# An earlier norm, small operations moved to ScalarE and one-hot tables merged in a woven trunk kernel

### Which function is being tuned?

```python
for l in range(2):
    h = rmsnorm(x); p = h @ w_in
    x += concat(ssd(p), gated_delta(p), gla(p), dsa(p)) @ w_out
    x += cross_attention(rmsnorm(x), rmsnorm(mem))
    h = rmsnorm(x); q = h @ w_query               # 8 heads, two halves of 64
    s = einsum(q, sub_keys)                       # 2 x 128 scores per head and frame
    s1, i1 = top_k(s[0], 16); s2, i2 = top_k(s[1], 16)
    top, pos = top_k(s1[:, None] + s2[None], 16)  # of 256 candidates
    e = i1[pos // 16] * 128 + i2[pos % 16]        # expert numbers
    gate = softmax(top)
    x += sum_k gate_k * gelu(u_tab[e_k] . h) * v_tab[e_k]
```

### What was edited?

- The first norm of a half writes its scratch into `tm` instead of `y`; the wait for the placed h moves into `gdn`, ahead of its first write to `y`.
- In `select`, the casts of indices and places, the negated maximum and the gate's scaling run on ScalarE; each one-hot step is one VectorE instruction of 512 elements instead of two of 256. h of the second tile is placed after eight steps, by the same rule as before.
- The bound on gelu's argument is a Relu on ScalarE ahead of the Exp, instead of a maximum on VectorE.
- `weave`: the streams take turns in going first, credit may be saved for three turns instead of two, PE's credit beside the experts is 0.55 instead of 0.50, and the assumed cost of a VectorE instruction is changed.

```diff
-        return {"pe": 0.0, "act": 0.22 + n / 1300.0, "dve": 0.07 + n / 900.0}[self.engine]
+        return {"pe": 0.0, "act": 0.22 + n / 1300.0, "dve": 0.13 + n / 960.0}[self.engine]
...
-        return c + 0.06
+        return c
...
-        if phase_free:
-            yield K.att.issued("act", ("h placed", 1), phase_free)
-            act.wait_ge(K.att.act_done, K.att.mark("act", ("h placed", 1), phase_free))
...
+        if before:
+            yield K.att.issued("act", ("h placed", 1), before)
+            dve.wait_ge(K.att.act_done, K.att.mark("act", ("h placed", 1), before))
         yield S.issued("act", "gdn sigmoid")
...
+        def finish(n):
+            c, hd = STEPS[n]
+            yield S.issued("dve", ("rden", n))
+            act.wait_ge(S.dve_done, S.mark("dve", ("rden", n)))
+            yield a.inc(nc.scalar.activation(K.region("gate", 2, P)[:, tile_of(c) % 2, hd * PK:(hd + 1) * PK], ex, ACT.Copy, scale=rden), ("gate", n))
+            E.label(tile_of(c), hd)
...
+            yield a.inc(nc.scalar.activation(if1, i1, ACT.Copy))
...
+            yield a.link(nc.scalar.activation(negm, top[:, 0:1], ACT.Copy, scale=-1.0))
...
+            yield a.inc(nc.scalar.activation(pf, pab, ACT.Copy), ("floats", n))
...
-            for a_ in range(2):
-                yield v.inc(nc.vector.tensor_tensor(hot[:, a_], bc(pf[:, a_, :], 2, PK), bc(iota, 1, PK), ALU.is_equal), n=256)
-            v.own()
-            for a_ in range(2):
-                yield v.inc(nc.vector.tensor_tensor(hot[:, a_], hot[:, a_], bc(if1[:, a_, :], 1, PK), ALU.mult), n=256)
-            v.own()
+            yield S.issued("act", ("floats", n))
+            dve.wait_ge(S.act_done, S.mark("act", ("floats", n)))
+            yield v.link(nc.vector.tensor_tensor(hot, bc(pf, 3, PK), bc(bc(iota, 1, PK), 1, 2), ALU.is_equal), n=512)
+            yield v.link(nc.vector.tensor_tensor(hot, hot, bc(if1, 2, PK), ALU.mult), n=512)
...
-                    dve.wait_ge(K.z_made, G + 1)
-                    nc.vector.tensor_scalar(z[:, at], z[:, at], LOW / 0.0713548162726, None, ALU.max).then_inc(K.z_done, 1)
...
+                    nc.scalar.activation(z[:, at], z[:, at], ACT.Relu, scale=0.0713548162726, bias=K.con("guard")).then_inc(K.sig_steps, 1)
+                    act.wait_ge(K.sig_steps, 3 * G + 1)
+                    nc.scalar.activation(z[:, at], z[:, at], ACT.Exp, scale=-1.0, bias=K.con("guard")).then_inc(K.sig_steps, 1)
...
-        yield norm_stage(S, "mix ", tiles, y, K.par("mix_g"), None, hT, wide, x_need, PHASES[n - 1] if n else None)
+        yield norm_stage(S, "mix ", tiles, K.region("tm", HT, D), K.par("mix_g"), None, hT, wide, x_need)
...
-CREDIT_BESIDE = {"pe": 0.50, "dve": 0.62, "act": 0.85}
+BURST = 3
+CREDIT_BESIDE = {"pe": 0.55, "dve": 0.62, "act": 0.85}
...
-            pool[e] = min(pool[e] + more, 2 * more)
-            for S, _ in work:
+            pool[e] = min(pool[e] + more, BURST * more)
+            for S, _ in work[::1 if turn % 2 else -1]:
```

More of the change, by code:

```diff
@@ L60 @@
                ("bd_gdn", 256), ("bd_gla", 256), ("bones", 128), ("eps", 1), ("one", 1), ("iota", 16),
-               ("valid", 128)])
+               ("valid", 128), ("guard", 1)])
 RING_U, RING_V, RING_DIAG = 6, 8, 4
@@ L114, in constants @@
     put("valid", np.where((i < 64) & (j >= 64), NEG, 0.0))
+    put("guard", -LOW)
     return c
@@ L138, in __init__ @@
     def __init__(self, nc, dram, marks):
-        self.nc, self.dram, self.marks = nc, dram, marks
+        self.nc, self.dram, self.marks, self.counted = nc, dram, marks, {}
         self.arena = nc.alloc_sbuf_tensor("arena", [P, ARENA], f32)
@@ L247, in also @@
     def also(self, name):
-        self.S.K.marks[self.S.key(self.engine, name)] = self.S.count[self.engine]
+        self.S.K.counted[self.S.key(self.engine, name)] = self.S.count[self.engine]
     def own(self):
@@ L290, in refine, with norm_stage @@
     yield v.link(nc.vector.scalar_tensor_tensor(r, t, 1.5, r, ALU.add, ALU.mult), "refined")
-def norm_stage(S, tag, src, xn, gain, row, dst, banks, x_need, phase_free):
+def norm_stage(S, tag, src, xn, gain, row, dst, banks, x_need):
     K, nc = S.K, S.K.nc
@@ L1010, in head_norm_act, with gdn @@
     yield a.inc(nc.scalar.activation(rinv, rinv, ACT.Exp, scale=-0.5), tag + "root")
-def gdn(S, half, banks):
+def gdn(S, half, banks, before):
     K, nc = S.K, S.K.nc
@@ L1862, in select @@
     i1, if1 = tmp(2, PK).bitcast(u32), tmp(2, PK)
-    pos, pa, pb = (tmp(PK).bitcast(u32) for _ in range(3))
+    pos, pab = tmp(PK).bitcast(u32), tmp(2, PK).bitcast(u32)
     pf, e = tmp(2, PK), tmp(2, PK)
@@ L1892, in scalar, with place @@
         act.wait_ge(M.pe_done, M.mark("pe", ("query", 0), S.phase))
-        for n, (c, hd) in enumerate(STEPS):
[L1894 to L1899, removed]
+        def place(c):
+            t = tile_of(c)
+            if t >= 2:
+                yield E.summed(TILE * (t - 1))
+                act.wait_ge(K.v_free, TILE * (t - 1))
+            yield a.inc(nc.scalar.activation(hb[:, t % 2, :], y[:, c, :], ACT.Copy), ("h placed", c), n=D)
+        def finish(n):
[4 more added lines that the diff above has]
+            E.label(tile_of(c), hd)
+        for n, (c, hd) in enumerate(STEPS):
+            if n == 0 or n == 1 and tile_of(1) < 2:
+                yield from place(n)
             yield S.issued("pe", ("scored", n))
@@ L1906, in scalar @@
             if n:
[L1907 to L1912, removed]
+                yield from finish(n - 1)
+            if n == 8 and tile_of(1) >= 2:
+                yield from place(1)
+            yield S.issued("dve", ("second", n))
+            act.wait_ge(S.dve_done, S.mark("dve", ("second", n)))
+            yield a.inc(nc.scalar.activation(if1, i1, ACT.Copy))
+            yield S.issued("dve", ("best", n))
+            act.wait_ge(S.dve_done, S.mark("dve", ("best", n)))
+            yield a.link(nc.scalar.activation(negm, top[:, 0:1], ACT.Copy, scale=-1.0))
+            yield S.issued("dve", ("top", n))
+            act.wait_ge(S.dve_done, S.mark("dve", ("top", n)))
+            yield a.inc(nc.scalar.activation(ex, top, ACT.Exp, bias=negm, accum_out=den), ("soft", n))
+            yield S.issued("dve", ("places", n))
+            act.wait_ge(S.dve_done, S.mark("dve", ("places", n)))
+            yield a.inc(nc.scalar.activation(pf, pab, ACT.Copy), ("floats", n))
+        yield from finish(15)
     def vector(dve):
@@ L1922, in vector @@
                 dve.wait_ge(S.act_done, S.mark("act", ("soft", n - 1)))
[L1923 to L1926, removed]
+                yield v.inc(nc.vector.reciprocal(rden, den), ("rden", n - 1))
             yield S.issued("act", ("copied", n))
@@ L1939, in vector @@
                 yield v.link(nc.vector.max_index(i1[:, i, 8:16], s1[:, i, 8:16], w1), ("second", n), n=P)
-            yield v.inc(nc.vector.tensor_copy(if1, i1))
             yield v.link(nc.vector.tensor_tensor(cand.rearrange("p (a b) -> p a b", a=PK), bc(s1[:, 0, :], 2, PK), bc(s1[:, 1, :], 1, PK), ALU.add), n=256)
-            yield v.link(nc.vector.max(top[:, 0:8], cand), n=256)
+            yield v.link(nc.vector.max(top[:, 0:8], cand), ("best", n), n=256)
             yield v.inc(nc.vector.max_index(pos[:, 0:8], top[:, 0:8], cand), n=256)
             yield v.link(nc.vector.match_replace(cidx, top[:, 0:8], cand, TAKEN), n=256)
-            yield v.link(nc.vector.max(top[:, 8:16], cidx), n=256)
+            yield v.link(nc.vector.max(top[:, 8:16], cidx), ("top", n), n=256)
             yield v.link(nc.vector.max_index(pos[:, 8:16], top[:, 8:16], cidx), n=256)
[L1947 to L1951, removed]
-            for a_ in range(2):
-                yield v.inc(nc.vector.tensor_tensor(hot[:, a_], bc(pf[:, a_, :], 2, PK), bc(iota, 1, PK), ALU.is_equal), n=256)
-            v.own()
-            for a_ in range(2):
-                yield v.inc(nc.vector.tensor_tensor(hot[:, a_], hot[:, a_], bc(if1[:, a_, :], 1, PK), ALU.mult), n=256)
-            v.own()
+            yield v.inc(nc.vector.tensor_scalar(pab[:, 0, :], pos, 4, None, ALU.logical_shift_right))
+            yield v.inc(nc.vector.tensor_scalar(pab[:, 1, :], pos, 15, None, ALU.bitwise_and), ("places", n))
+            yield S.issued("act", ("floats", n))
+            dve.wait_ge(S.act_done, S.mark("act", ("floats", n)))
+            yield v.link(nc.vector.tensor_tensor(hot, bc(pf, 3, PK), bc(bc(iota, 1, PK), 1, 2), ALU.is_equal), n=512)
+            yield v.link(nc.vector.tensor_tensor(hot, hot, bc(if1, 2, PK), ALU.mult), n=512)
             yield v.link(nc.vector.tensor_reduce(e.rearrange("p a k -> p (a k)"), hot.rearrange("p a k i -> p (a k) i"), AX.X, ALU.add), n=512)
@@ L1962, in vector @@
         dve.wait_ge(S.act_done, S.mark("act", ("soft", 15)))
-        yield v.link(nc.vector.reciprocal(rden, den))
-        yield v.inc(nc.vector.tensor_scalar(K.region("gate", 2, P)[:, tile_of(1) % 2, 7 * PK:8 * PK], ex, rden, None, ALU.mult), ("gate", 15))
-        E.label(tile_of(1), 7)
```

(40 more changed lines are left out.)

### Where does the old version spend its time?

The page is one execution under the profiler, slowest core; times in us unless marked ns, Lnnn a source line. Parts: engine busy times, 40 slices in busy tenths (PEclk is TensorE's granted clock), DMA queues, the critical chain, the costliest instruction groups (busy, mean ns, idle before and its releaser), DMA issues. The chain is left out here.

```text
span 4163.2 us, 38975 instructions
## 1 busy us (share of the span) xinstructions
PE 3349.3 (80%) x10776; PEld 1863.7 (45%) x10776; DVE 2657.6 (64%) x7298; ACT 1002.2 (24%) x3171; POOL 2209.1 (53%) x2052
## 2 busy tenths in 40 slices
PE   7657577899986787799986778789998587877877
PEld 6546333455464533345544643345555463322332
DVE  3451599677654299856576249967766518985554
ACT  2221122233321122222232112222233122222222
POOL 0000377777730077766770027777774006777776
PEclk9867788999986788999996888999999678899999
DMA  3002599999942199999991349999996127999999
GB/s 144 31 20 97 188 375 369 387 410 410 386 177 76 68 364 368 364 396 354 409 382 49 116 159 373 366 376 410 410 397 242 43 69 299 373 368 406 409 407 366
DMA packets 347960, 1188.05 MB, mean 285 GB/s; under 512 B 34528, under 2 KB 75488, under 8 KB 341984
## 3 DMA queue, kind: packets, MB, share of 16 engines
q0 software_dynamic: 294912, 1073.87, 66.9%
q1 hardware_dynamic: 52832, 111.67, 7.4%
HBM read 1183.30 MB, written 2.10 MB: 285 GB/s over the span
## 5 line engine op out<-in xcount | busy, mean ns | idle before, releaser
L2070 POOL DMA_INDIRECT arena<-in_peer_u,arena x1024 | 1080.2, 1055 | 1590.0 <-DVE arena L1924 1272.1
L2098 DVE SCALAR_TENSOR_TENSOR arena<-arena 128x1024 f32<-128x1024 f32 x1024 | 1254.1, 1225 | 571.4 <-DMA arena<-in_peer_u,arena 552.5
L2176 PE MATMUL ps<-arena 128*128 128x512 f32 x2048 | 1156.2, 647 | 323.3 <-ACT arena L2161 264.2
L2078 POOL DMA_INDIRECT arena<-in_peer_v,arena x1024 | 1128.7, 1102 | 348.3 <-issue 252.9
L2180 PE MATMUL ps<-arena 128*128 128x512 f32 x2048 | 1126.2, 632 | 0.0
L2176 PEld LDWEIGHTS ps<-arena 128*128 128x128 f32 x2048 | 378.0, 201 | 798.7 <-ACT arena L2161 461.8
L2180 PEld LDWEIGHTS ps<-arena 128*128 128x128 f32 x2048 | 401.4, 202 | 378.1 <-issue 361.4
L2161 ACT ACTIVATE arena<-arena 128x128 f32<-128x128 f32 x1024 | 384.3, 391 | 374.5 <-DVE arena L2128 338.5
L2151 ACT ACTIVATE arena<-arena 128x4 f32<-128x4 f32 x256 | 52.8, 206 | 1158.1 <-DVE arena L2122 1158.1
L402 PE MATMUL ps<-arena 128*128 128x256 f32 x896 | 245.5, 383 | 1.8 <-DVE arena L431 1.0
L402 PEld LDWEIGHTS ps<-arena 128*128 128x128 f32 x896 | 170.6, 192 | 146.8 <-issue 135.8
(11 more groups left out here) (355 smaller groups left out, 3618.7 us busy)
## 6 DMA issues: line engine op xcount, KB each, us to landing
arena<-in_w_in SPq DMA_DIRECT2D x36, 1024.0 KB, 8.0
arena<-in_w_out SPq DMA_DIRECT2D x16, 1024.0 KB, 7.8
arena<-in_peer_wq SPq DMA_DIRECT2D x16, 1024.0 KB, 5.2
arena<-in_peer_u,arena POOLq DMA_INDIRECT x1024, 6.9
arena<-in_peer_v,arena POOLq DMA_INDIRECT x1024, 7.0
arena<-in_w_in SPq DMA_DIRECT2D x8, 848.0 KB, 6.5
arena<-in_w_in SPq DMA_DIRECT2D x4, 1120.0 KB, 8.1
arena<-in_w_in SPq DMA_DIRECT2D x4, 1040.0 KB, 8.0
```

The lines of the kernel that those rows point to most:

```text
L2070: pool.indirect_dma_start(u[:, g % RING_U, :], None, K.dram["peer_u"], bass.IndirectOffsetOnAxis(idx[:, (g // TILE) % 2, g % TILE:g % TILE ...
L2078: pool.indirect_dma_start(v[:, g % RING_V, :], None, K.dram["peer_v"], bass.IndirectOffsetOnAxis(idx[:, (g // TILE) % 2, g % TILE:g % TILE ...
L2098: nc.vector.scalar_tensor_tensor(u[:, s % RING_U, :], u[:, s % RING_U, :], 1.0, hb[:, (s // TILE) % 2, :], ALU.mult, ALU.mult, accum_out=d ...
L2176: nc.tensor.matmul(K.ps[:, 0, :], diag[:, g % RING_DIAG, :], v[:, g % RING_V, 0:512], start=(g % TILE == 0), stop=(g % TILE == TILE - 1), ...
```

### What were the times without the change?

| what | value |
|---|---|
| median of three runs | 4156.22 us (4144.39 to 4162.04) |
| profiled execution | 4164.49 us, span 4163.2 us |
| busy PE / DVE / ACT / POOL | 3349.3 / 2657.6 / 1002.2 / 2209.1 us |
| HBM read | 1183.30 MB, mean 285 GB/s |
| mean granted TensorE clock | 0.882 |

### What happened to the run time?

Faster: a run takes 7.9% less time than it did.

The changed kernel takes 3833.54 us (median of 4 runs, 3813.04 to 3840.07) against 4159.13 us before (4144.39 to 4163.5): a ratio of 0.9215, 95% interval 0.917 to 0.9259, about 325 us faster. The profiled execution has a span of 3838.8 us; the mean granted TensorE clock rose from 0.882 to 0.918.

What follows compares the result with a forecast made beforehand. With DMA engines full during gathers, the gaps, where mixers finish alone, were where time could come from. Gaps -225, VectorE's relief -15 and PE's share +60 gave -180 us: 3,980 us, range 3,870 to 4,110.

Steps and rivals of the forecast that it cites:

- The gaps: Three later halves, mixers finishing alone without gathers: about 265 us each, to shrink by 75 us each, 225 us in all.
- a pace of 0.32: Mixing beside gathers: 440 us replaced about 140 of the 400 us taken alone, so at most 95 us a gap.
- the discount: Gap saving lowered from at most 95 us to 75 us each because VectorE would be shared.
- VectorE's relief: Selection steps and gathers: some 130 us less VectorE busy time, mostly off the path; about 15 us saved in the last half.
- The norm's wait as the reason: Next half's first norm writes into y, so waits for the eighth selection step; another scratch helps offer up to 300 us.
- the priority of attention: The selection is always served first, making the mixers late; taking turns helps offer them up to 300 us more beside gathers.
- TensorE's larger share, +60 us: Beside the gathers: the mixers' larger PE share, with PE already at 50 of 50 us, costs near 60 us.
- The 36 to 37 gathers in 50 us: While gathers run, this many with DMA engines at 0.98 to 1.03, so time can come only from the gaps.
- The way to slower: Shared VectorE, waiting for ScalarE's casts, slows three halves' gathers by 0.3 us; mixers gain little: about 4,230 us; slower 0.09.

### Why was the prediction wrong?

The prediction was 3,980 us, 3,870 to 4,110; the kernel took 3833.54 us. The direction and the place of the gain were right, but the size was missed and one of two causes carried less than it was given. The gaps below are the three stretches without gathers in which GpSimd waits for the gates of a selection while the mixers of the next half finish alone.

**The main cause.** Before, the selection of one half held VectorE's order from its first to its last step. Attention, which holds the selection, was served first, and by the code its lane never had to pause, so the credit of VectorE time that the weave hands out each turn was used up, and the next half's mixers had no VectorE instruction issued until the selection ended. The first VectorE step of their norm, a 0.15 us instruction on two columns, started at 751.4 us in the second half, though ScalarE had its squares by 580 us. In the changed kernel it starts at 471.3 us. With the norm's wait taken away alone (it waited until h of the second tile had been copied out of its scratch), that step still started at 754.6 us, 287 us after its input was there, and the time stayed (ratio 0.9996); with turns added to that and nothing else, it started at 467.6 us and the kernel took 3869.31 us against 4162.4 us, which is 293 of the 325 us. With one pause per selection step in place of the turns (VectorE's lane goes on only once ScalarE's Exp of that step is issued), it took 3938.33 us. VectorE takes its instructions in the order in which they were issued, so the place in that order was the wait. The Trainium skill, "TensorE: Matmul & The Clock Gate", in the table at its head, gives VectorE's queue as a strict FIFO, where TensorE may pull weight loads ahead; the trace agrees, by the step that was held 287 us.

**The gaps: the step that failed by size.** They were to shrink by 75 us each, 225 in all: a head start of 300 us at a pace of 0.32 (gap saved per us of head start) is at most 95, lowered to 75 because VectorE would be shared. They shrank by 395.4 us (from 264.0, 266.8 and 266.4 to 130.2, 124.8 and 146.8 us), 132 us each; 133.8 us in the first gap for a head start of 280 us is a pace of 0.48. With the early norm and the pause alone, attention still first, the gaps shrank by 267.7 us, and the first by 96.3 us for the same head start: a pace of 0.34. So the pace held for mixers that are served second, and the discount was not due. What the sum lacked was a price for being served first in turn: turns in place of the pause took another 66.7 us off the gaps (from 529.5 to 462.8 us; 69 us by the medians). It also lacked one for VectorE's relief in the gaps, 34.8 us (from 436.6 to 401.8 us, the kernel with the early norm and the whole new weave beside the changed one). The 26.2 us between 462.8 and 436.6 us lie between two kernels of the same median time, 3869.31 and 3869.25 us, and are not read as an effect. All gaps are those of one profiled execution each.

The head start could be used although VectorE was full: from 650 to 700 us, beside the selection, matmuls rose from 83 to 161, while VectorE stayed near 46 of 50 us and the DMA share rose from 0.98 to 1.03. The projection falls there: for each half 416 matmuls, 26 instructions on ScalarE and one on VectorE. By 775 us all 416 of its matmuls had run with turns, and 324 with the pause.

**The norm's wait as the reason: half right.** The prediction named two reasons why the mixers were late, the norm's wait for the copied h and the priority of attention. Taking the wait away alone was worth nothing. In the changed kernel it is worth 62 us by the medians (3895.69 us with the wait put back) and 50 us by the ratios, since only there do the mixers get VectorE while the selection runs. In the first half the changed selection places h of the second tile in its second step, not after eight, so there the wait put back costs little (a gap of 133.0 instead of 130.2 us).

**TensorE's larger share, +60 us: the size came out, the reason not.** The first three runs of gathers lengthened by 18, 15 and 21 us. But turns alone, at the old TensorE credit of 0.50, and the whole new weave (turns, larger credit, longer saving, new assumed cost) took the same time, 3869.31 us (3854.31 to 3894.85) and 3869.25 us, so the larger credit has no cost or gain of its own that can be seen, and that the size came out was luck. More of the mixers' work lies beside the gathers; which engine or queue slows them was not isolated. The sum had given no working for this term. (The 36 to 37 gathers in 50 us that the prediction read as full are those beside the selection; beside the mixers, from 750 to 1100 us, 34 to 40 ran before the change.)

**VectorE's relief: misplaced.** The prediction put it at 130 us busy and 15 us of time, all in the last half. VectorE's busy time fell by 110.9 us. The last half's selection did get 16 us shorter (from 291.8 to 275.5 us, first search to last row of indices), but no time came back: the last half took 721.0 us from its first gather to the end, after 711.4, within the spread of the runs. The relief showed in the gaps: with the earlier norm and the new weave but without the moves to ScalarE and the merged tables the kernel took 3869.25 us, 36 us more than the changed one by the medians and 23 us by the ratios, with intervals that just overlap.

**The way to slower** did not come: VectorE waited only 9.0 us in the whole run for the casts that ScalarE now makes in the selection. Its price of 4,230 us does not follow from its terms either: 0.3 us on each of the 768 pairs of gathers in three halves would be 230 us, against the 74 us added.

Left open: turns, or the moves to ScalarE, each without the earlier norm and without the other were not run. The first gap of the changed kernel still holds 98 matmuls of the output projection and 128 of the queries, with the cross-attention between them; what would bring them ahead was not tested.

### What carries over to other kernels?

Where several streams are woven into one order of issue, look for the first small instruction of the later stream and compare its start with the time at which its input was ready; here a 0.15 us step behind another stream's 280 us of work decided more than any saving in that work. A wait taken away does nothing while priority holds the same instruction back; with the wait gone, taking turns added no instruction and gave nearly the whole gain here. A pace read from a stretch holds for the order of service in that stretch: with the same head start the gaps fell by 267.7 us where the mixers were served second and by 334.4 us where they were served in turn.

### What did the runs show of the hardware?

A ScalarE instruction on 128x4 took 206 ns as an Exp with a constant scale and 297 ns with its bias in a tile. The Trainium skill, "ScalarE: Activation LUTs", section What ACT_TABLE_LOAD costs, gives about 93 ns for each such pointer operand; the two lines agree, at 91. The gate's scaling, 264 ns on VectorE, took 303 ns on ScalarE. Two one-hot instructions of 256 elements at 423 ns became one of 512 at 691, so a merge saves 155 ns, and the two of them 0.31 us a step where the prediction had put 0.42. From 650 to 700 us the granted clock was 0.90 before, a mix of its full and its half level (2.4 and 1.2 GHz), with TensorE busy for 39.45 of 50 us; in the changed kernel it was 1.00, the full level throughout, with TensorE busy for 49.62 of 50 us. Over the span the mean rose from 0.882 to 0.918, which is, estimated from these means, some 982 us at the half level before and 630 us after. TensorE's busy time fell from 3349.3 to 3225.6 us with the same 10,776 matmuls; the clock fits that, but its share in it was not isolated.
